# Which FFN stages of a ten-stage fp32 block open with two weight parts side by side

**Trace summary.** The page is one execution under the profiler, slowest core; times in us unless marked ns, Lnnn a source line. Parts: engine busy times, 40 slices in busy tenths (PEclk is TensorE's granted clock), DMA queues, the critical chain, the costliest instruction groups (busy, mean ns, idle before and its releaser), DMA issues.

```text
span 1951.7 us, 26207 instructions
## 1 busy us (share of the span) xinstructions
PE 1913.4 (98%) x10964; PEld 1652.6 (85%) x10964; DVE 1349.3 (69%) x1476; ACT 977.6 (50%) x1231; POOL 151.6 (8%) x157
## 2 busy tenths in 40 slices
PE   9999999999999999999999999999999999999997
PEld 7888878988888888788888888888887888888886
DVE  6877676787677766768776554568765655568864
ACT  5444565544444446555444655454444655454442
POOL 0000512100000005111000210000000110000000
PEclk9999999999999999999999999999999999999999
DMA  7555523354555545324545444445544443444552
GB/s 281 200 180 184 193 108 109 131 201 177 184 199 188 187 180 190 108 94 166 194 172 188 154 158 144 160 164 184 189 168 176 135 164 136 168 156 174 193 178 81
DMA packets 48357, 326.79 MB, mean 167 GB/s; under 512 B 5616, under 2 KB 5616, under 8 KB 13040
## 3 DMA queue, kind: packets, MB, share of 16 engines
q1 hardware_dynamic: 47376, 322.73, 46.2%
q10 hardware_dynamic: 864, 2.39, 0.3%
HBM read 324.05 MB, written 1.05 MB: 167 GB/s over the span
## 4 chain that ended last, share of the span: by engine, by line
PE 83%; issue 9%; DVE 4%; ACT 2%; DMA 1%; POOL 0%; SPq 0%; POOLq 0%; DVEq 0%; ACTq 0%
PE ps L521 29%; PE ps L523 15%; PE ps L509 8%; PE ps L511 8%; PE ps L510 8%; PE ps L755 2%; PE ps L515 2%; PE ps L710 1%; PE ps L712 1%; PE ps L711 1%; PE ps L722 1%; DMA raw<-in_parts 1%; DVE w_lo L324 1%; PE ps L744 1%; PE ps L516 1%
## 5 line engine op out<-in xcount | busy, mean ns | idle before, releaser
L317 ACT CAST w_hi<-raw 128x2048 fp32r<-128x2048 f32 (+3 forms) x314 | 580.4, 1849 | 566.2 <-PE ps L523 361.6
L324 DVE TENSOR_TENSOR w_lo<-raw,w_hi 128x2048 fp32r<-128x2048 f32 (+3 forms) x314 | 698.6, 2227 | 234.7 <-ACT w_hi L317 231.9
L521 PE MATMUL ps<-x_hl,w_hi 128*128 128x512 f32 x1968 | 494.2, 393 | 2.1 <-DVE w_lo L324 2.1
L521 PEld LDWEIGHTS ps<-x_hl,w_hi 128*128 128x128 f32 x1968 | 353.7, 189 | 66.4 <-DVE w_lo L324 2.8
L523 PEld LDWEIGHTS ps<-x_hl,w_lo 128*128 128x128 f32 x1968 | 268.5, 190 | 19.3
L523 PE MATMUL ps<-x_hl,w_lo 128*128 128x256 f32 x1968 | 274.3, 282 | 0.0
L521 PE MATMUL ps<-hid_hl,w_hi 128*128 128x512 f32 x1056 | 268.9, 394 | 0.0
L509 PE MATMUL ps<-w_hi,x_hl 128*128 128x512 f32 (+3 forms) x672 | 263.0, 391 | 2.1 <-DVE x_hl L1569 2.1
L511 PE MATMUL ps<-w_hi,x_hl 128*128 128x512 f32 (+3 forms) x672 | 255.3, 380 | 0.0
L510 PE MATMUL ps<-w_lo,x_hl 128*128 128x512 f32 (+3 forms) x672 | 254.3, 378 | 0.0
L1667 DVE TENSOR_REDUCE ffn_tmp<-ps 128x512 f32<-128x1024 f32 x132 | 161.2, 1223 | 104.7 <-PE ps L523 103.9
(11 more groups left out here) (258 smaller groups left out, 2045.3 us busy)
## 6 DMA issues: line engine op xcount, KB each, us to landing
raw<-in_parts SPq DMA_DIRECT2D x274, 1024.0 KB, 4.8
raw<-in_parts SPq DMA_DIRECT2D x24, 768.0 KB, 4.1
raw<-in_parts SPq DMA_DIRECT2D x4, 928.0 KB, 4.6
raw<-in_parts SPq DMA_DIRECT2D x4, 864.0 KB, 4.4
raw<-in_parts SPq DMA_DIRECT2D x6, 512.0 KB, 3.8
raw<-in_parts SPq DMA_DIRECT2D x4, 576.0 KB, 4.2
const<-in_const ACTq DMA_DIRECT2D x1, 1098.0 KB, 10.4
h<-in_x_t SPq DMA_DIRECT2D x4, 256.0 KB, 6.0
```

What stands on the lines that cost most here:

```text
L317: nc.scalar.copy(w_hi[:, i % RING, 0:n_of(i)], raw[:, i % RING, 0:n_of(i)]).then_inc(high_ready, 1)
L324: nc.vector.tensor_tensor(w_lo[:, s, 0:n], raw[:, s, 0:n], w_hi[:, s, 0:n].bitcast(F32), ALU.subtract).then_inc(low_ready, 1)
L521: nc.tensor.matmul(ps[:, bank, :], w_h(c), hl(c).rearrange("p x n -> p (x n)"), start=start and c == 0, stop=False, skip_group_check=True)
```

**Timings so far.**

| | before |
|---|---|
| median of 3 executions | 1952.26 us (1950.6 to 1952.41) |
| profiled execution | 1953.59 us |
| its span | 1951.7 us |
| PE busy | 1913.4 us (98%), 10964 matmuls |
| DVE busy | 1349.3 us (69%) |
| ACT busy | 977.6 us (50%) |
| mean granted clock of PE | 0.992 of full speed |
| chain that ended last | PE 83%, issue 9%, DVE 4%, ACT 2% |

**Reference program.**

```python
def swiglu(x, w_gate, w_up, w_down):
    return (jax.nn.silu(x @ w_gate) * (x @ w_up)) @ w_down
...
    for l in range(DEPTH):                       # first_block, DEPTH = 2
        h = h + 0.5 * swiglu(rms_norm(h, ffn1_norm[l]), ffn1_w_gate[l], ffn1_w_up[l], ffn1_w_down[l])
        h = h + hybrid_mixer(rms_norm(h, mix_norm[l]), w_in[l], ...)
        h = h + 0.5 * swiglu(rms_norm(h, ffn2_norm[l]), ffn2_w_gate[l], ffn2_w_up[l], ffn2_w_down[l])
...
    x = x + rms_norm_2(merged @ w_o, n_post_mix) # hybrid_layer, the second block: two of these
    h = rms_norm_2(x, n_pre_ffn)
    gu = h @ w_ffn_gu
    ffn = (jax.nn.silu(gu[..., :D_FF_2]) * gu[..., D_FF_2:]) @ w_ffn_down
    return x + rms_norm_2(ffn, n_post_ffn)
```

**Modification.** It gives another condition to the list `CHUNKWISE`, which every stage reads. Before, it was set for s = 7, 8 and 9; after, for s = 2, 3, 5, 7, 8 and 9. So it is new for the second FFN of layer 0 (after a mixer), the first FFN of layer 1 (after an FFN) and the second FFN of layer 1 (after a mixer). Nothing else is edited; what `ffn` does in these stages follows from the flag.

```diff
-CHUNKWISE = [s > 0 and STAGES[s - 1][0] in ("mix2", "ff2") for s in range(len(STAGES))]
+CHUNKWISE = [s > 0 and (t not in MIXERS or STAGES[s - 1][0] == "ff2") for s, (t, _, _) in enumerate(STAGES)]
```

**Predicted.** TensorE, busy 98% of the span, was taken to bound the kernel; 1952.3 + 15.9 (waits) + 7 (slow clock) gave 1975 us. The forecast was 1974.5 us, range 1967 to 1979 us.

**After the run.** The edit cost 1.2% of the run time.

| | before | after |
|---|---|---|
| median of 4 executions each | 1952.34 us | 1976.16 us (1975.0 to 1976.54) |
| ratio of the times, 95% interval | | 1.012 (1.0107 to 1.0133) |
| span of the profiled execution | 1951.7 us | 1974.2 us |
| PE busy | 1913.4 us | 1919.9 us, the same 10964 matmuls |
| DVE busy | 1349.3 us | 1348.4 us |

A forecast was written before the change was run, and what follows sets the result against it.

The forecast's parts named there:

- No gain, since there was no wait to fill: At the entries of s = 2, 3 and 5 TensorE waits for no chunk of x, so two parts per chunk fill nothing.
- The new wait: Before its first matmul at s = 2, 3 and 5 TensorE waits for part 1's split: 5.4, 5.1, 5.4 us, together 15.9 us.
- The first split of the pairs at s = 2 and 5: VectorE's split of part 1, first of two splits taking 5.03 us together at s = 2; put at most about 2.75 us.
- The clock: After each pause of over 5 us, 4 to 6 us at clock 0.50 lose 2 to 3 us, about 7 us together.
- All of it on the path: The 15.9 us of waits at the three entries all lengthen the time, since TensorE runs without a gap before and after.
- the later parts were split in time: Later weight parts are split in time, by the order that s = 9 already runs without waits.
- The way to end not slower: Part 1 is split before TensorE arrives, as at s = 9; time stays at 1952 us; chance of within 0.2% 0.03.

**Why the prediction was right.**

The main cause of the measured outcome is a wait: ahead of the first matmul of the FFN TensorE now waits until VectorE has split the second weight part, 4.96 to 5.32 us in each of the three stages in which the flag is new, 15.6 us in all, and after each of these pauses it runs for a few microseconds at half its clock, 6.5 us in all. The old kernel with this one wait added and nothing else took 1975.2 us, against 1976.2 us for the changed kernel and 1952.9 us for the old one beside it. The steps of the prediction, one by one:

- No gain, since there was no wait to fill: right. Taking two parts for each chunk of x can only fill a wait where TensorE runs out of chunks. In the three new stages it didn't run out of them. The 4.2 us of waits for chunks all lay at two entries where the flag had been set before (s = 7 and 9), and they were 4.3 us after. With the order by chunks kept and the new wait all but gone, the kernel took 1955.7 us, so there was indeed no gain.
- The new wait, put at 5.4, 5.1 and 5.4 us, 15.9 us together: right, measured 5.32, 4.96 and 5.31 us. (The first split of the pairs at s = 2 and 5 was put at 2.75 us at most; it took 2.83 us in the old kernel, which changes little.) The wait could be read from the trace of the old kernel, since the split's place in VectorE's order doesn't depend on what TensorE does next. The Trainium skill says on the page "PSUM — Partial Sum Buffer", section "Engine vs sequencer instructions", that VectorE's queue is strictly first in, first out; the trace agrees, as the split that TensorE needed at 364.44 us began at 361.57 us, behind the last write of x. Nothing in its data asked for that order: its operand from ScalarE was done at 354.65 us, and with the split moved ahead of the last chunks two waits of 0.96 us were all that was left.
- The clock, put at 4 to 6 us of matmuls at 0.50 behind each pause, which lose 2 to 3 us each, about 7 us: right, measured about 4 to 6 us at 0.50 and losses of 1.6, 2.7 and 2.2 us, 6.5 us together. The evidence was the entry of the last stage, s = 9, where the granted clock stood at 0.50 for some 5 us after the matmuls resumed. With the idle TensorE given matmuls to do during the waits, the clock stayed at 1.00, the two parts took 11.4 us instead of 12.9 to 14.0 us, and the time fell by 5.7 us. The Trainium skill describes on the page "TensorE: Matmul & The Clock Gate", section "What's actually happening", a gate that halves 2.4 GHz to 1.2 GHz for an engine that has not been busy; the trace agrees in its two levels, 1.00 and 0.50.
- All of it on the path: right. The two terms make 22.1 us and the span grew by 22.5 us, so nothing was won back later; and the later parts were split in time, as forecast: the waits for splits at line 521 were 2.1 us before and 2.7 us after.
- The way to end not slower, part 1 split before TensorE arrives, was the right counterpart: with the split moved so that it ends about when TensorE arrives, the ratio to the old kernel was 1.0013 (at most 1.0023).

The size came out partly by luck. The forecast's terms, 1952.3 + 15.9 + 7, make 1975.2 us; it was put at 1974.5 us without a reason for the difference. Both terms were a little high: with the measured 15.6 and 6.5 us the sum is 1974.4 us, 1.7 us under the measured 1976.2 us. Most of these 1.7 us lie in which executions are compared: the profiled execution of the old kernel took 1953.59 us, 1.3 us over its median, and the two terms were measured against it. Executions of the old kernel differ by more than that (1950.6 to 1954.4 us). In the profiled pair another 0.7 us arose in the first stage, which the change doesn't touch: behind it TensorE was at the same matmul at 32.40 us instead of 31.74 us.

**What to carry to other kernels.**

Taking two weight parts for each chunk makes the first matmul need both parts. Before merging two loops that each fill a wait, look for the wait (here none in the new stages) and for the place of every operand's producer in its own engine's order; if the producer stands behind work that the first loop could have overlapped, merging turns overlap into idle time. And a pause of TensorE can cost more than its length: here three pauses of about 5 us cost another 6.5 us in slow matmuls, while two of 0.96 us left the clock at 1.00. Price the slow matmuls from a like pause in the same trace.

**What the runs showed of the hardware.**

The moment at which the clock falls isn't tied closely to the start of the pause. At the entry of s = 2 the changed kernel's clock fell some 2.3 us after the last matmul (0.84 in the stretch from 360 to 362 us, PE idle from about 359.1 us). In the old kernel with the wait added it fell some 5 us after it (1.00 until 362 us, 0.91 from 362 to 364 us, PE idle from about 358.6 us). The pauses were equal, 5.32 us, and in both the matmuls behind them ran at 0.50 for some 3 to 4 us. The times of the fall are worked out from the averages of the stretches, as one step from 1.00 to 0.50. In the four other pauses of these two kernels the clock fell 3.5 to 3.9 us after the last matmul.

The same split of 128x2048 took 2.28 us at s = 3 and 2.81 us at s = 2 and 5 in the changed kernel. At s = 2 GpSimd was adding squares until 362.2 us, into the first 0.7 us of the split that began at 361.57 us; the next split there, with GpSimd idle, took 2.28 us. The Trainium skill states on the page "SBUF — State Buffer", section "Who interferes with whom", that a VectorE instruction with two inputs in SBUF contends with a GpSimd instruction that reads SBUF; the 0.5 us fit that, but no run took the GpSimd work away. In the kernel with the split moved ahead, the split ran from 357.07 us for 2.82 us beside these adds, and the add that began at 357.82 us took 2.66 us, where the twelve of its kind in the old kernel took 0.80 to 0.81 us.
